# Two-block decoder on one Trainium2 core: first attention's output products issued per pair of heads

## The diff under test

`outputs` now takes a pair of heads instead of one head. It waits for the weights of the odd head of the pair and for the free bank, and then issues, for each of the four blocks of key tokens, the even head's matmul and the odd head's matmul in turn. The matmuls themselves, their operands and where they write are the same. Instead of four calls in a turn there are two: the first pair's after the sums of the third head, where the second head's outputs were; the second pair's at the end of the turn, behind the next turn's fourth projection, which was last before.

```diff
-            def outputs(i, hh):
-                p, half = hh % 2, slice(HEAD * (hh % 2), HEAD * (hh % 2) + HEAD)
-                if hh == 0:
+            def outputs(i, pair):
+
+                if pair == 0:
                     pe.wait_ge(v_grouped, i + 1)
-                pe.wait_ge(wt_masked, (i * 4 + hh) * 4 + 4)
-                if hh % 2 == 0:
-                    pe.wait_ge(o_taken, i * 2 + hh // 2 + 1)
+                pe.wait_ge(wt_masked, (i * 4 + 2 * pair + 1) * 4 + 4)
+                pe.wait_ge(o_taken, i * 2 + pair + 1)
                 for j in range(TC):
-                    mm = nc.tensor.matmul(pv[half, j * P:T], v_group[:, j, hh * HEAD:(hh + 1) * HEAD],
-                                          wt[:, p, z_cols(j)], start=(j == 0), stop=(j == TC - 1),
-                                          skip_group_check=True)
-                mm.then_inc(pv_done, 1)
+                    for p in range(2):
+                        hh = 2 * pair + p
+                        mm = nc.tensor.matmul(pv[p * HEAD:(p + 1) * HEAD, j * P:T], v_group[:, j, hh * HEAD:(hh + 1) * HEAD],
+                                              wt[:, p, z_cols(j)], start=(j == 0), stop=(j == TC - 1),
+                                              skip_group_check=True)
+                        if j == TC - 1:
+                            mm.then_inc(pv_done, 1)
 ...
                 scores(n + 2, 2)
                 sums(n + 1, 1)
-                outputs(i, 0)
                 if more:
                     project_chunk(i + 1, 1)
                 scores(n + 3, 3)
                 sums(n + 2, 2)
-                outputs(i, 1)
+                outputs(i, 0)
                 if more:
                     project_chunk(i + 1, 2)
                 sums(n + 3, 3)
-                outputs(i, 2)
                 if more:
                     pe.wait_ge(qk_taken, i * 4 + 6)
                     scores(n + 4, 0)
-                outputs(i, 3)
-                if more:
                     project_chunk(i + 1, 3)
+                outputs(i, 1)
```

## The computation

```python
def stick_breaking_attention(h, w_in, w_out):
    q, k, v = jnp.split(h @ w_in, 3, axis=-1)          # 16 heads of 64
    ...
    for blk in range(s // BLOCK):                      # 4 blocks of 128 tokens
        t0 = blk * BLOCK; kv_len = t0 + BLOCK
        z = jnp.einsum('bhtd,bhsd->bhts', qb, kb).astype(jnp.float32) * scale
        log_beta = jax.nn.log_sigmoid(z)
        log_keep = jnp.where(causal, log_beta - z, 0.0)
        later = lax.cumsum(log_keep, axis=3, reverse=True) - log_keep
        weights = jnp.where(causal, jnp.exp(log_beta + later), 0.0)
        outs.append(jnp.einsum('bhts,bhsd->bhtd', weights.astype(vb.dtype), vb))
    ...
    return o @ w_out
```

## The kernel as it stood

| | |
|---|---|
| median of 3 runs | 4386.22 us (4381.45 to 4388.09) |
| profiled execution | 4382.2 us, span 4380.5 us |
| granted TensorE clock, mean | 0.977 |
| TensorE matmul busy | 4147.8 us (95%) |
| VectorE busy | 2501.2 us (57%) |
| ScalarE busy | 1386.3 us (32%) |
| GpSimd busy | 884.9 us (20%) |
| output products (L1180), first to last start | 489.1 to 692.0 us |

### Profiler output for the unedited kernel

How to read it: one execution, slowest core, us unless ns; L and a number is a source line. 1 busy time by engine, 2 the same in 40 slices (tenths; PEclk the granted TensorE clock), 3 DMA queues, 4 the chain that set the end, 5 groups by cost and what they waited for, 6 DMA issues and landing times. The chain is left out here.

```text
span 4380.5 us, 56827 instructions
## 1 busy us (share of the span) xinstructions
PE 4147.8 (95%) x21398; PEld 3648.8 (83%) x21398; DVE 2501.2 (57%) x3547; ACT 1386.3 (32%) x1492; POOL 884.9 (20%) x564
## 2 busy tenths in 40 slices
PE   8999889999999999998999889998899999899997
PEld 7888667888888768886999879877899999899997
DVE  4333444334333574334677743335999976788886
ACT  3222453222222353222344321223333333233322
POOL 0000000000000000000011100000877772556763
PEclk9999999999999999998999999999999999999998
DMA  3334622223222213222212123224677779999995
GB/s 116 98 89 144 201 72 68 96 87 105 96 96 86 59 29 96 97 90 80 63 58 64 41 73 100 92 81 125 143 162 158 155 159 199 367 372 375 375 378 197
DMA packets 640771, 607.09 MB, mean 139 GB/s; under 512 B 131365, under 2 KB 586141, under 8 KB 640654
## 3 DMA queue, kind: packets, MB, share of 16 engines
q1 hardware_dynamic: 576142, 504.75, 38.3%
q0 software_dynamic: 64512, 100.82, 7.7%
HBM read 533.02 MB, written 71.43 MB: 138 GB/s over the span
## 5 line engine op out<-in xcount | busy, mean ns | idle before, releaser
L78 DVE TENSOR_TENSOR w_lo<-w_raw,w_hi 128x2048 fp32r<-128x2048 f32 (+2 forms) x326 | 667.4, 2049 | 589.2 <-ACT w_hi L72 589.1
L72 ACT CAST w_hi<-w_raw 128x2048 fp32r<-128x2048 f32 (+2 forms) x326 | 557.3, 1712 | 1164.7 <-PE psum L96 384.0
L94 PE MATMUL psum<-h_hi,w_hi 128*128 128x512 f32 x1552 | 611.8, 394 | 16.0 <-DVE w_lo L78 13.1
L96 PE MATMUL psum<-h_hi,w_lo 128*128 128x512 f32 x1552 | 607.0, 391 | 0.0
L95 PE MATMUL psum<-h_lo,w_hi 128*128 128x512 f32 x1552 | 606.8, 391 | 0.0
L2933 POOL DMA_INDIRECT gates_added<-pr_rows,pr_place x256 | 444.9, 1738 | 570.7 <-DVE pr_place L3004 444.2
L94 PE MATMUL psum<-h_hi_peer,w_hi 128*128 128x416 f32 (+1 forms) x1104 | 397.4, 360 | 30.8 <-DVE w_lo L3070 24.1
L95 PE MATMUL psum<-h_lo_peer,w_hi 128*128 128x416 f32 (+1 forms) x1104 | 392.4, 355 | 0.0
L96 PE MATMUL psum<-h_hi_peer,w_lo 128*128 128x416 f32 (+1 forms) x1104 | 392.1, 355 | 0.0
L3288 PE MATMUL psum<-pr_act_hi,w_hi 128*128 128x416 f32 x1024 | 361.8, 353 | 14.7 <-DVE pr_act_lo L3097 14.5
L94 PEld LDWEIGHTS psum<-h_hi,w_hi 128*128 128x128 f32 x1552 | 293.3, 189 | 83.3 <-issue 17.3
(11 more groups left out here) (494 smaller groups left out, 7588.2 us busy)
## 6 DMA issues: line engine op xcount, KB each, us to landing
w_raw<-in_ffn_w_gate_up_dram SPq DMA_DIRECT2D x176, 512.0 KB
w_raw<-in_peer_u_dram SPq DMA_DIRECT2D x256, 256.0 KB
w_raw<-in_peer_v_dram SPq DMA_DIRECT2D x128, 512.0 KB
w_raw<-in_w_in_dram SPq DMA_DIRECT2D x64, 512.0 KB
gates_added<-zeros SPq DMA_DIRECT2D x16, 1664.0 KB, 13.5
peer_hidden<-pr_q SPq DMA_DIRECT2D x64, 416.0 KB
pr_back<-peer_hidden SPq DMA_DIRECT2D x64, 416.0 KB
pr_gate<-gates_added SPq DMA_DIRECT2D x64, 416.0 KB
```

Of the source, the lines that this page charges most:

```text
L72: c.nc.scalar.copy(c.hi[:, slot, :cols], c.raw[:, slot, :cols]).then_inc(c.hi_ready, 1)
L78: c.nc.vector.tensor_tensor(c.lo[:, slot, :cols], c.raw[:, slot, :cols], c.hi[:, slot, :cols].bitcast(F32), ALU.subtract).then_inc(c.lo_re ...
L94: c.nc.tensor.matmul(out, w_hi, x_hi, start=(n == 0), stop=False)
L96: mm = c.nc.tensor.matmul(out, w_lo, x_hi, start=False, stop=(n == last))
```

## Expected

The prediction took TensorE to bound the first three turns of this attention; 4386.2 less 11.4 saved there plus about 0.7 given back made 4375.5 us, range 4368 to 4388.

## Measured

New time over old: 0.9976, so close to no change.

| | before | after |
|---|---|---|
| median | 4384.05 us (15 runs, 4374.77 to 4391.12) | 4375.34 us (15 runs, 4369.83 to 4379.84) |
| ratio to before | | 0.9976, 95% interval 0.9969 to 0.9983 |
| span of the profiled execution | 4380.5 us | 4376.1 us |

The kernel became faster by 0.24%. With the interval that is 7.5 to 13.6 us of 4384, 10.5 us in the middle; the two medians lie 8.7 us apart.

A forecast was written before the change was run, and what follows sets the result against it.

The forecast's parts named there:

- TensorE bounds the first three turns: First three turns of the attention: TensorE runs without gaps, one head's output products taking 2.30 us, so savings there count fully.
- these two waits: Start of a turn: TensorE's waits for the split weights, 5.3 us each, hang on ScalarE and stay.
- A pair takes about 2.7 us, one step more than one head: Output products: halves work side by side, so a pair costs 2.30 us plus a first-block step of 0.4, instead of 4.6.
- The term for the three turns: First three turns: six pairs save 1.9 us each, 11.4 us in all, all on the path.
- The last turn loses 0 to 2 us: Last turn: products of heads one and three no longer fill time while others are made; 0 to 2 us lost.
- The final pair has nothing in front of it: End of last turn: the pair waits for the fourth head's weights, where 4.70 us of two heads ran closed up.
- The strongest way to the other side: Halves do not overlap: 2.30 us stay per head, last turn pays one more head, 2.3 us: 4388.5 us.

## Afterwards

### Why the time fell, and where the prediction was off

The main cause of the gain: the two heads of a pair write different halves of the bank's partitions, and TensorE works on both halves at the same time when their matmuls stand near each other in the queue. A pair of heads takes 2.31 us where one head alone took 2.30. With order and place unchanged but both heads written into the same half, a pair took 4.45 us and the first three turns took 172.2 us, as before the change (172.9); in the changed kernel they take 158.0. The Trainium skill, "TensorEngine Tiling (Array Packing)", section "Key Properties", says that different tiles of the array run weight loads and matmuls in parallel; the trace agrees, with these 2.31 and 4.45 us.

The prediction, step by step:

- **TensorE bounds the first three turns, so every microsecond taken out there counts.** Right in the main: the three turns became 14.9 us shorter. But TensorE did not run without gaps there, as the prediction had it: twice it waited 5.3 us for weights of the projection, which VectorE splits into a high and a low part for it. The prediction had these two waits staying, hung on ScalarE, and they did stay; the row names VectorE, which in turn had waited 5.7 us for ScalarE's high part ahead of the second of them.
- **A pair takes about 2.7 us, one step more than one head.** The mechanism was right, the size off: 2.31 us. Both halves start together (two 512-column matmuls ran within the first 0.2 us), so no step is lost. The term for the three turns was 11.4 us, and they became 14.9 us shorter. The sharing is 13.7 of that (six pairs, 4.60 less 2.31 each). Some 0.8 us more is the clock: the projection behind each of the two waits of 5.3 us starts at half clock, and the first of them took 8.14 us before (granted clock 0.67) and 7.26 after (0.76), the second 7.01 and 7.10 (0.80 and 0.78). No change touched these two projections, and they took 7.01 to 8.34 us in the seven kernels profiled (before, after and five variants), so this part looks like chance. The remaining 0.4 us fits the one place in a turn that no longer has outputs between sums and projection: there the sums took 2.81 us for 2.91 and the projection 5.63 for 5.67 (read from the starts, not tried).
- **The last turn loses 0 to 2 us.** This step failed: it lost 4.85 us (39.03 to 43.88). The prediction saw that the products of heads one and three had filled time there, but it counted waits alone and left out what TensorE's granted clock does behind them. It also passed over the wait of 5.84 us ahead of the third head's scores of the last turn, which leaves the clock at 0.5. Before, the clock came back to 1.0 in the last 0.4 us of the second head's sums, and the first head's outputs right behind them kept TensorE at work. With these outputs moved away, a gap of 1.3 us stood there, the clock stayed at about 0.5, and the fourth head's scores took 4.57 us for 2.35. The third head's sums behind them slowed as well, the first pair came later, and ScalarE had to wait 3.7 us for it before it could write the next weights. Six matmuls for nothing, 1.96 us, put into that gap brought the clock back and the last turn from 43.88 to 39.44 us; giving the last turn its old order brought it to 38.88 and the whole kernel to 4366.85 us, a ratio of 0.9961 (0.9947 to 0.9974) to the kernel before. How much such a gap costs depends on when the clock comes back: with all matmuls of the even head issued before those of the odd head it came back ahead of the gap and fell again behind it, and the scores took 3.82 us.
- **The final pair has nothing in front of it while it waits for the fourth head's weights.** Right, 2.26 us of wait. Behind the wait the pair ran at a granted clock of 0.59 and took 4.07 us, not 2.31, so it was only 0.6 us shorter than the two heads of before, 4.70 us. From the fourth head's sums to the output projection the turn is 0.88 us longer.
- **The strongest way to the other side, halves that do not overlap, 4388.5 us, 2.3 us more than before.** It did not happen. What it would have cost is shown by both heads written into the same half: the three turns and the last took 217.84 us together for 211.90, 5.9 us more (one profile; its one run of 4383.36 us does not show it). With the halves used but head after head, the kernel took 4384.69 us, a ratio of 0.9997 (0.9987 to 1.0006): the gain was gone.

That the forecast came so close is luck. The two errors of size nearly cancelled: 11.4 less 0.7 is 10.7 us, 14.9 less 4.85 is 10.05 us, and the measured ratio of 0.9976 (0.9969 to 0.9983) is 7.5 to 13.6 us of 4384. So 4375.5 us was forecast for a median of 4375.34, closer than the terms were.

Which part of the change did the work: taking turns on two halves. Moving the pair behind the fourth projection did not: with the pair ahead of the projection it waited 0.05 us, and the three turns took 157.94 us for 157.97.

One reading to be careful with: the profiled spans differ by only 4.4 us (4380.5 and 4376.1), less than the 10.05 us above. 1.63 us of this lie ahead of the first touched call, where the granted clock happened to be 0.75 and not 0.80. At the output projection the kernel after was still 8.2 us ahead (695.74 and 687.54). The other 3.8 us lie in later layers that the change does not touch. From the output projection to the end the seven profiled kernels took 3676.7 to 3690.8 us, so 3.8 us between two single profiles is within what these layers vary by; what varies there was not looked into.

### What to carry to other kernels

Matmuls that are only 64 columns wide and write different halves of the partitions should be issued in turn, not one group after the other: here a pair of heads then cost what one head had cost, 2.31 us for 4.60; group after group it took 3.86. Before work is moved out of a stretch where TensorE has just waited, look at the granted clock of that stretch: work that fills a gap there may be what brings the clock back, and here 2 us of it were worth 4.4. So a reordering that pays in the steady turns should be looked at by itself in the last one: here nothing else filled its gaps, and the last turn was better left as it was, by 5.0 us (43.88 and 38.88).

### What the runs showed of the hardware that was not expected

- Sharing of the array was complete: two heads in 2.31 us, one in 2.30, with float32 operands and two 512-column matmuls running from the start.
- Matmuls on different halves started in another order than the code issues them. With the heads issued one after the other, the odd head's first 512-column matmul ran beside the even head's first 256-column one, with three of the even head's records still to start, and the pair took 3.86 us, not 4.60. All eight pairs of that kernel show this order. The Trainium skill, "TensorE: Matmul & The Clock Gate", "Part 3: Packing small matmuls — row/col tiling", section "The mechanism", has matmuls start and end in strict order of the queue; the start seen here differs from that if the queue has the order of the code, and the measurement decides.
- Behind a gap of only 1.3 us between matmuls the clock fell. In the kernel with the heads one after the other the granted clock was 1.00 for 1.3 us ahead of the gap and in it, and 0.50 from 0.8 us behind it on.
- The same code at the same place took 11.97 to 14.89 us in seven profiled executions (from the first head's sums to the third head's scores of the first turn), ahead of all that was changed, at granted clocks of 0.80 down to 0.58 where they were read. Differences of two or three microseconds between two single profiles can thus be the clock's alone.
